# Branch weights, w_out and the second norm's rows loaded piece by piece during the delta rule

### Which function is being tuned?

```python
# mixer, one layer; x is (1, 1024, 1024) plus 16 meta rows, all float32
h = layer_norm(concat(meta, x), ln0_g, ln0_b)
y_a = y_pool @ w_br_pool                     # 512 x 1024: branch weights, pooling part
o = gated_delta_rule_chunked(q, k, v, beta, g)   # 17 chunks of 64, 8 heads of 128
y_b = (rms_normed(o) * silu(z)) @ w_br_delta # 1024 x 1024: branch weights, delta part
merged = sigmoid(gate_pool) * y_a + sigmoid(gate_delta) * y_b
h = layer_norm(ALPHA * h + merged @ w_out, ln1_g, ln1_b)   # the "second norm"
# PEER: 8 heads x top 16 of 16,384 experts for each token
q = h @ wq; s1, s2 = q1 @ k1.T, q2 @ k2.T; idx, gate = top 16 of the sums
hid = dot(u[idx], h); out = sum(gelu(hid) * gate * v[idx])
h = layer_norm(ALPHA * h + out, ln2_g, ln2_b)
```

### What does the change do?

Three things are done.

- In the delta rule, SyncE's loop over chunks 4 to 16 issues weight pieces of 512 KB between the loads of AN and ZT. One row block of the delta part of the branch weights goes over the values of two chunks already turned, one block of the pooling part or of `w_out` over the keys of two chunks already read.
- The second half of `w_out` and the rows of the second norm get tiles that live through the delta rule and the mix (`w_out_late`, `norm1`), and are loaded in the same loop. The two norm rows come after chunk 4's matrices, the four pieces of `w_out_late` after those of chunks 6, 8, 10 and 12.
- The three loads at the start of the mix stage are gone, and the waits count pieces instead of one load.

```diff
@@ delta_phase, SyncE
+            def load_delta_weights(h):
+                sp.wait_ge(sig["vr_raw"], 2 * h + 2)
+                sp.dma_start(k["w_delta"][:, h], w_br[:, h]).then_inc(k["w_delta_in"], 16)
+
+            def load_over_keys(g):
+                sp.wait_ge(sig["read_raw"], 2 * (2 * g + 2))
+                if 2 * g + 1 >= FIRST_OWN:
+                    sp.wait_ge(sig["qk_raw"], o_of(2 * g + 1) + 1)
+                if g < POOL_GROUPS:
+                    sp.dma_start(k["w_pool"][:, g], w_br[:, HEADS + g]).then_inc(k["w_pool_in"], 16)
+                else:
+                    sp.dma_start(k["w_out"][:, g - POOL_GROUPS], w_out[:, g - POOL_GROUPS]).then_inc(k["w_out_in"], 16)
+
             for c in range(RING, N_CHUNKS):
                 n = n_of(c)
                 sp.wait_ge(sig["m64"], n - RING)
                 sp.wait_ge(sig["z64"], n - RING)
                 load_inverse(sp, k, io, c)
-
-            sp.wait_ge(sig["kr_raw"], N_CHUNKS)
-            sp.wait_ge(sig["vr_raw"], N_CHUNKS)
-            w_br = io["w_branches"].rearrange("p (b c) -> p b c", c=D)
-            sp.dma_start(k["w_pool"], w_br[:, HEADS:]).then_inc(k["w_pool_in"], 16)
-            sp.dma_start(k["w_delta"], w_br[:, :HEADS]).then_inc(k["w_delta_in"], 16)
-            sp.wait_ge(sig["read_raw"], 2 * LAST)
-            sp.wait_ge(sig["qk_raw"], 1)
-            sp.dma_start(k["w_out"], io["w_out"].rearrange("p (b c) -> p b c", c=D)[:, :DB // 2]).then_inc(k["w_out_in"], 16)
+                if c == RING:
+                    for i in range(2):
+                        sp.dma_start(k["norm1"][:, i], row_bcast(io[("ln1_g", "ln1_b")[i]])).then_inc(k["norm1_in"], 16)
+                elif c % 2:
+                    load_delta_weights((c - 5) // 2)
+                    if c >= 7:
+                        load_over_keys((c - 7) // 2)
+                elif c < 14:
+                    b = (c - 6) // 2
+                    sp.dma_start(k["w_out_late"][:, b], w_out[:, DB // 2 + b]).then_inc(k["w_out_late_in"], 16)
+            for g in range(5, HEADS):
+                if g > 5:
+                    load_delta_weights(g)
+                load_over_keys(g)
@@ mix_phase, SyncE
-            sp.dma_start(WO[1], io["w_out"].rearrange("p (b c) -> p b c", c=D)[:, DB // 2:]).then_inc(wo_in, 16)
-            sp.dma_start(gain[:], row_bcast(io["ln1_g"])).then_inc(norm_in, 16)
-            sp.dma_start(bias[:], row_bcast(io["ln1_b"])).then_inc(norm_in, 16)
             load_query(sp, k, io, 0)
@@ mix_phase, TensorE
-            pe.wait_ge(k["w_delta_in"], 16)
+            pe.wait_ge(k["w_delta_in"], 16 * HEADS)
...
-            pe.wait_ge(wo_in, 16)
+            pe.wait_ge(k["w_out_late_in"], 16 * (DB // 2))
@@ build
             k["oT"] = late(own_scope, "oT", [P, HEADS, OWN])
+            k["w_out_late"] = late(own_scope, "w_out_late", [P, DB // 2, D])
+            k["norm1"] = late(own_scope, "norm1", [P, 2, D])
```

More of the change, by code:

```diff
@@ L1266, in _ @@
                 load_inverse(sp, k, io, c)
+            w_br = io["w_branches"].rearrange("p (b c) -> p b c", c=D)
+            w_out = io["w_out"].rearrange("p (b c) -> p b c", c=D)
+            def load_delta_weights(h):
[9 more added lines that the diff above has]
+                    sp.dma_start(k["w_out"][:, g - POOL_GROUPS], w_out[:, g - POOL_GROUPS]).then_inc(k["w_out_in"], 16)
             for c in range(RING, N_CHUNKS):
@@ L1365, in _ @@
                     pe.wait_ge(sig["o"], 1)
-                    pe.wait_ge(k["w_pool_in"], 16)
+                    pe.wait_ge(k["w_pool_in"], 16 * POOL_GROUPS)
                     branch_a(range(1))
@@ L1584, in mix_phase @@
     with Phase(nc, "mix") as ph:
-        WD, WO = k["w_delta"], (k["w_out"], ph.sb("w_out", [P, DB // 2, D])[:])
-        gain, bias = ph.sb("gain", [P, D]), ph.sb("bias", [P, D])
+        WD, WO = k["w_delta"], (k["w_out"], k["w_out_late"][:])
+        gain, bias = (k["norm1"][:, i] for i in range(2))
         oT, mT = k["oT"], ph.sb("mT", [P, DB, OWN])
@@ L1592, in mix_phase @@
         MX = ph.ps("mx", [P, NH, 512])
-        wo_in, norm_in = ph.sem("wo_in"), ph.sem("norm_in")
         sig = {n: ph.sem(n) for n in ("yb", "ma", "mb", "merged", "mt", "mT", "mix", "var", "std", "h1", "ht", "h1T")}
@@ L1649, in _ @@
             pe.wait_ge(sig["mT"], 1)
-            pe.wait_ge(k["w_out_in"], 16)
+            pe.wait_ge(k["w_out_in"], 16 * (DB // 2))
             out(0, 0)
@@ L1683, in _ @@
             nc.vector.tensor_scalar(std[:], mv[:, 1:2], LN_EPS, None, ALU.add).then_inc(sig["var"], 1)
-            dve.wait_ge(norm_in, 32)
+            dve.wait_ge(k["norm1_in"], 32)
             ch.step(stt(out=h(0), in0=h(0), scalar=mv[:, 0:1], in1=gain[:, 0:512], op0=ALU.subtract, op1=ALU.mult))
@@ L2050, in build @@
             k["rows"] = [space[:, r * 2 * D:(r + 1) * 2 * D] for space in spaces for r in range(N_CHUNKS * HEADS * CHUNK // (2 * D))]
-            for n in ("w_pool_in", "w_delta_in", "w_out_in", "keys_in", "norm2_in"):
+            for n in ("w_pool_in", "w_delta_in", "w_out_in", "w_out_late_in", "norm1_in", "keys_in", "norm2_in"):
                 k[n] = nc.alloc_semaphore(n)
```

### What does the profiler show before the change?

How to read it: one execution, slowest core, us unless ns; L and a number is a source line. 1 busy time by engine, 2 the same in 40 slices (tenths; PEclk the granted TensorE clock), 3 DMA queues, 4 the chain that set the end, 5 groups by cost and what they waited for, 6 DMA issues and landing times. The chain is left out here.

```text
span 933.1 us, 13516 instructions; the slowest of 8 cores (925.2 to 933.1 us)
## 1 busy us (share of the span) xinstructions
PE 781.2 (84%) x5096; PEld 557.0 (60%) x5096; DVE 583.9 (63%) x1270; ACT 276.8 (30%) x572; POOL 316.4 (34%) x313
## 2 busy tenths in 40 slices
PE   6999999999979979999997988775666767677876
PEld 4889999899968768888644953222222222232332
DVE  7636776779856767877522866565647474744345
ACT  5543445522246723322200241211102121210112
POOL 6612333310000077787200425342332423433430
PEclk9999999999999999999998998788888888878778
DMA  8114224232386711110979799999999999999995
GB/s 242 38 28 121 56 63 76 58 72 91 50 267 241 254 46 45 43 38 28 354 192 345 264 332 334 339 330 341 334 339 324 345 333 339 330 339 340 333 338 202
DMA packets 64487, 200.20 MB, mean 215 GB/s; under 512 B 31223, under 2 KB 37895, under 8 KB 46120
## 3 DMA queue, kind: packets, MB, share of 16 engines
q0 software_dynamic: 18736, 134.23, 42.5%
q1 hardware_dynamic: 36856, 62.90, 22.1%
q10 hardware_dynamic: 8832, 2.23, 1.3%
HBM read 193.79 MB, written 5.55 MB: 214 GB/s over the span
## 5 line engine op out<-in xcount | busy, mean ns | idle before, releaser
L1814 PE MATMUL peer_acc<-kT,peer_diag 128*128 128x512 f32 x168 | 95.2, 719 | 35.1 <-ACT peer_diag L1868 35.0
L1814 PE MATMUL peer_acc<-peer_rows,peer_diag 128*128 128x512 f32 x176 | 94.8, 701 | 34.4 <-ACT peer_diag L1868 34.4
L1814 PE MATMUL peer_acc<-vT,peer_diag 128*128 128x512 f32 x168 | 90.7, 690 | 33.9 <-ACT peer_diag L1868 33.9
L1814 PEld LDWEIGHTS peer_acc<-peer_rows,peer_diag 128*128 128x128 f32 x176 | 38.8, 226 | 90.1 <-issue 48.0
L1814 PEld LDWEIGHTS peer_acc<-kT,peer_diag 128*128 128x128 f32 x168 | 38.1, 234 | 89.8 <-issue 45.4
L1863 ACT ACTIVATE peer_gelu<-peer_hid 128x4 f32<-128x4 f32 (+2 forms) x36 | 7.4, 205 | 279.4 <-DVE vT L1946 97.9
L1814 PEld LDWEIGHTS peer_acc<-vT,peer_diag 128*128 128x128 f32 x168 | 36.3, 222 | 87.0 <-issue 44.5
L1946 DVE SCALAR_TENSOR_TENSOR peer_rows<-peer_rows,h_own 128x1024 f32<-128x1024 f32 x44 | 53.1, 1224 | 50.2 <-DMA peer_rows<-in_peer_uv,peer_idx 50.1
L1946 DVE SCALAR_TENSOR_TENSOR vT<-vT,h_own 128x1024 f32<-128x1024 f32 x42 | 51.1, 1224 | 52.3 <-DMA vT<-in_peer_uv,peer_idx 52.2
L1946 DVE SCALAR_TENSOR_TENSOR kT<-kT,h_own 128x1024 f32<-128x1024 f32 x42 | 51.1, 1225 | 49.2 <-DMA kT<-in_peer_uv,peer_idx 49.2
L1769 POOL DMA_INDIRECT peer_rows<-in_peer_uv,peer_idx x42 | 47.1, 1121 | 85.2 <-PE peer_acc L1814 77.0
(11 more groups left out here) (409 smaller groups left out, 1486.9 us busy)
## 6 DMA issues: line engine op xcount, KB each, us to landing
own_wg<-in_w_gates SPq DMA_DIRECT2D x12, 1024.0 KB, 7.0
w_kv<-in_w_kv SPq DMA_DIRECT2D x15, 512.0 KB, 4.3
kT<-in_x SPq DMA_DIRECT2D x8, 512.0 KB, 10.0
vT<-in_w_branches SPq DMA_DIRECT2D x1, 4096.0 KB, 22.2
w_query<-in_w_query SPq DMA_DIRECT2D x4, 1024.0 KB, 23.9
w_own<-in_w_own SPq DMA_DIRECT2D x7, 512.0 KB, 6.5
a_skewed<-room ACTq DMA_DIRECT2D x8, 272.0 KB, 4.1
an<-a_skewed SPq DMA_DIRECT2D x17, 128.0 KB
```

The lines of the kernel that those rows point to most:

```text
L1814: return nc.tensor.matmul(ACC[:, c, :], DIAG[s % DIAGS][:], ROWS[s % RING][:, D + c * 512:D + (c + 1) * 512], start=False, stop=s == SLOTS ...
```

### How long did it take before?

| what | value |
|---|---|
| median time of 3 runs | 928.83 us |
| span of the profiled execution, slowest core (4) | 933.1 us |
| spans of the eight cores | 925.2 to 933.1 us |
| PE / DVE / ACT / POOL busy, share of the span | 84% / 63% / 30% / 34% |
| HBM read over the span | 193.79 MB |
| gathers (queue q0) | 134.23 MB |
| delta rule ends, mix begins | about 471 us |
| mix ends, experts begin | about 508 us |
| chain that ended last, largest line of PE | peer_acc L1814, 8% |
| the same, DMA in all | 20% |

### What happened to the run time?

The edit cost 0.9% of the run time.

Timed on one chip, the changed kernel takes 938.58 us (median of 4 runs, 937.72 to 939.31) against 929.5 us (4 runs, 928.59 to 930.3): ratio 1.009, interval 1.0069 to 1.0111. It is about 9 us slower, and outside the forecast range.

The account below looks back on a forecast made before the run. TensorE was taken to bound the delta rule and the gathers to set the end. With 0 us removed and 0 to 1 us added, the forecast was 928.8 us, range 926.4 to 932.0.

Parts of the forecast that it names:

- No weight is waited for, so 0 us leave the path: Around the mix stage: delta-branch weights, second half of w_out and second norm's bias all land before they are wanted; 0 us removed.
- The query weights land about 9 us sooner, and nothing waits for them: After 3 MB leave the mix stage: query weights perhaps 9 us sooner, but gathers wait for VectorE's indices; no gain.
- The DMA engines are busy for 0.13, the pieces add 107 GB/s, the whole needs less than half of the DMA's time, so delays vanish in the slack: Delta rule, bounded by TensorE: at most 1.5 MB more per two chunks; AN and ZT, asked a group ahead, absorb delays.
- The way to the slower side: Delta rule: pieces queued ahead of AN and ZT use up slack; 0.5 us in seven groups, 1 us at chunk 5; 933.3 us.
- 0 to 1 us added: Delta rule: the forecast's whole added cost of the new weight pieces, against 0 us removed.

### Why was the prediction wrong?

**The main cause.** The change makes the kernel 9 us slower because the loop's own small loads (AN and ZT, 128 KB each) move at 45 to 49 GB/s with a DMA share of 0.13 to 0.15, the share of 2 of the 16 engines, and these two then had to carry their part of the new weights as well. That is 4 x 64 KB plus 3 x 32 KB in each group of two chunks, and a round of loads takes 16.1 us, where the group's computing takes 14.15 us. TensorE waits 8.5 to 10.6 us for ZT instead of about 2 us, and the delta rule grew from 140.6 to 150.3 us. With AN and ZT each split into two loads whose slowest dimension is 64, and every new piece left in place, no core waits for ZT and the delta rule takes 140.6 us; it ran in 929.8 and 930.3 us, against 930.6 for the kernel before in the same batch. The kernel before with the same split had a ratio of 0.9992 (0.9966 to 1.0019) to itself without it, so the split repairs the change and adds no gain of its own.

The Trainium skill says so in general, on its page "DMA: Bandwidth & Descriptors", section "Why a DMA increments its semaphore by 16 and not by 1": a load issued by SyncE or ScalarE is shared among the largest number of engines, at most 16, that divides the slowest dimension of both its sides. By that rule a slowest dimension of 2 gives two engines; the trace's share of 0.13 to 0.15 agrees. No record here names the engine of a packet, so "two" rests on that share, the rate, the run with the split loads, and the packets' times: in a group of the kernel before mostly two are under way at once (10.6 of 14.15 us) and never more than three, with the loads split up to 17.

Point by point:

- **"No weight is waited for, so 0 us leave the path": right.** The mix took 37.3 us before and 37.2 after, although 3 MB of loads left it.
- **"The query weights land about 9 us sooner, and nothing waits for them": right.** They landed in 12.5 instead of 23.9 us, 11.4 us sooner, and the mix kept its length; from the experts' first matmul to the first gather after the early two it was 17.3 us, 16.6 before.
- **"The DMA engines are busy for 0.13, the pieces add 107 GB/s, the whole needs less than half of the DMA's time, so delays vanish in the slack": the step that failed.** The estimate of the mean was right, 0.49 and 157 GB/s in the same stretch. But the share is a mean over 16 engines. A share of 0.13 in these stretches was two engines busy most of the time, and the slack that was counted on belonged to the other fourteen. By their bytes each of the two had 256 KB a group, an estimate of 11.7 us at the rate of 352 KB in 16.1 us; in the trace before, packets were under way for 12.6 us of 14.15 (core 4). So 1.6 to 2.4 us were free, and the new pieces asked each of the two for 96 KB, by the same rate 4.4 us. "0 to 1 us added" was 9.6.
- **The way to the slower side was named, at 933.3 us.** Pieces ahead of AN and ZT use up the slack, 0.5 us a group and 1 us more at the broadcast norm rows. The wait was the right one; its reason, the place behind the pieces in one queue, was not, as the run with the pieces on another queue shows (below). Nor was its size: 0.8 to 2.3 us, five times, about 16 us apart (core 5), from a queue that issued without a pause and so never caught up. The norm rows were not the worst place; between 340 and 354 us, where they were loaded, TensorE waited for no load on that core.
- **A term left out: the clock.** From the slowest core before to the slowest after, the waits for ZT grew by 7.2 us (2.5 to 9.7), TensorE's busy time by 3.1 (131.1 to 134.2), with the same matmuls, and the stage by 8.9 (140.9 to 149.8); other idle time shrank by 1.4. In the stretches with the longest waits the granted clock falls, to 0.88 at 382 to 396 us and, within that, to 0.57, mostly the lower level of 1.2 GHz, from 388 to 392 us, right after TensorE had been busy for 2.82 of 4 us (stretch, its length, then busy us and instructions of PE, PEld, DVE, ACT and POOL, clock, DMA share, GB/s):

```profile
384.00:388.00 4.00, 2.82 (x44) 2.39 (x38) 2.35 (x5) 1.12 (x3) 2.39 (x2) 1.00 0.83 267
388.00:392.00 4.00, 3.02 (x46) 3.05 (x48) 1.45 (x4) 0.37 (x1) 4.00 (x5) 0.57 0.20 57
```

  Over the whole stage the mean clock is 0.955 to 0.977 on the eight cores, against 1.00 on six cores and 0.99 on two before the change.

What the other runs excluded. Half as many pieces of twice the size gave 938.5 us and a delta rule of 148.7 us, so the number of issues is not it. As many pieces with an eighth of the bytes gave 930.8 us and 140.7 us, so bytes are, and, with the run with the split loads, only where they share the engines of AN and ZT. The pieces on ScalarE's queue, away from AN and ZT, gave 943.8 us and 153.8 us, so it is not their order in one queue. The Trainium skill ("DMA: Bandwidth & Descriptors", section "Issuing engines are not separate DMA queues") says that loads of all issuing engines end on the same 16 engines; this run agrees. It was even worse than the shared queue by 3.5 us of delta rule; the ratios, 1.013 (1.0082 to 1.0179) and 1.009 (1.0069 to 1.0111), overlap in their intervals, and the cause is open. With the loads of the mix stage put back, so that two pieces a group remain (320 KB on the two engines, 14.6 us by the same rate), the time was 930.4 us, the ratio to before 0.9996 (0.994 to 1.0053).

### What carries over to other kernels?

Before putting loads into a stretch because its DMA share is low, look at how the loads already there are spread: a share near a small number of sixteenths, and a rate to match, can mean, as here, a few full engines beside many idle ones. Give every load a slowest dimension that divides well (the 64 or 128 rows, not the 2 halves) before others are put beside it. And ask first what waits for the loads that are moved: here nothing did, so there was no gain to set against the risk.

### What did the runs show that was not expected?

- The issue of a ZT load, 128 KB, takes 2.8 to 4.3 us in the changed kernel, and the longer issues of 512 KB pieces 2.8 to 4.1 us (core 5, 340 to 430 us): four times the bytes for no more time. The same issue takes 0.5 us where the queue has paused before it. A load that two engines carry isn't small for the queue behind it.
- Moving the pieces to ScalarE's queue made them no better neighbours: ratio 1.013 against 1.009, delta rule 153.8 against 150.3 us. The pieces landed sooner there, and AN and ZT later.
- In that run one core went through 16 us a group at a granted clock of 0.81 with TensorE busy for 15.95 of 16 us and waited 3.8 us in all for ZT, while another waited 13.2 us at a clock of 0.89 to 1.00 between 354 and 410 us; their delta rules took 154.4 and 154.6 us. Two stages of one length can have different causes, so clock and waits are to be read core by core. That the pieces brought the low clock is not shown: with the mix stage's loads put back four cores had as low a clock in this stage (0.88 to 0.89 in the mean) with at most 1.4 us of waits for ZT.
